# Raw weight buffers by phase of a two-layer trunk, and the attention's query and key preparation rearranged

**Trace summary.** One profiled execution on the slowest core, in us unless ns is written; L12 is line 12 of the kernel. 1 busy time (PEld: TensorE's weight loads), 2 busy tenths in 40 slices (PEclk: granted clock), 3 DMA queues, 4 the chain that ended last, 5 costly groups with the idle time before them and its releaser, 6 DMA issues.

```text
span 1688.8 us, 22182 instructions
## 1 busy us (share of the span) xinstructions
PE 1570.7 (93%) x7736; PEld 1315.8 (78%) x7736; DVE 1395.5 (83%) x1547; ACT 1065.1 (63%) x1290; POOL 75.8 (4%) x79
## 2 busy tenths in 40 slices
PE   3999888889998788899999999999999999999996
PEld 2997776678876577788888888888888888888885
DVE  5798677776776765898998998998998998998996
ACT  1564543443424422887887887887887887878873
POOL 0002350000000310000000000000000000000000
PEclk9899889999999897999999999999999999999998
DMA  8468219677695203799999999999999999999992
GB/s 322 127 204 317 77 57 318 216 271 247 242 338 173 100 1 150 258 369 344 360 360 353 348 372 354 348 368 343 362 370 339 365 358 344 365 365 345 362 365 106
DMA packets 146806, 480.69 MB, mean 285 GB/s; under 512 B 8874, under 2 KB 23488, under 8 KB 140608
## 3 DMA queue, kind: packets, MB, share of 16 engines
q1 hardware_dynamic: 142112, 478.69, 77.2%
q10 hardware_dynamic: 4640, 1.30, 0.3%
HBM read 478.92 MB, written 1.05 MB: 284 GB/s over the span
## 4 chain that ended last, share of the span: by engine, by line
PE 73%; DVE 10%; DMA 9%; ACT 4%; POOL 2%; issue 2%; SPq 0%; DVEq 0%; ACTq 0%
PE bank L587 58%; PE bank L650 4%; DMA raw<-in_ffn_w_in_dram 3%; DVE acc L446 2%; DVE wlo L432 2%; PE bank L566 2%; PE bank L896 2%; DMA raw<-in_ffn_w_out_dram 2%; ACT whi L420 2%; DMA raw<-in_ssd_w_in_dram 1%; DMA raw<-in_ada_w_dram 1%; DMA raw<-in_ssd_w_out_dram 1%; PE bank L555 1%; PE bank L505 1%; DMA double<-in_moe_w_in_dram 1%
## 5 line engine op out<-in xcount | busy, mean ns | idle before, releaser
L469 DVE TENSOR_TENSOR wlo<-double,whi 128x1024 fp32r<-128x1024 f32 x448 | 531.3, 1222 | 35.4 <-ACT whi L460 22.2
L460 ACT ACTIVATE whi<-double 128x1024 fp32r<-128x1024 f32 x448 | 465.3, 1060 | 82.2 <-PE bank L587 73.2
L587 PE MATMUL bank<-whi,xeTh 128*128 128x512 f32 x896 | 293.7, 397 | 4.5 <-DVE wlo L469 4.5
L587 PE MATMUL bank<-wlo,xeTh 128*128 128x512 f32 x896 | 287.7, 391 | 0.0
L587 PE MATMUL bank<-whi,xeTl 128*128 128x512 f32 x896 | 287.7, 391 | 0.0
L469 DVE TENSOR_TENSOR wlo<-more_raw,whi 128x1024 fp32r<-128x1024 f32 x224 | 267.1, 1222 | 16.0 <-ACT whi L460 8.3
L420 ACT ACTIVATE whi<-raw 128x1024 fp32r<-128x1024 f32 (+1 forms) x142 | 145.1, 1050 | 208.0 <-DMA raw<-in_ffn_w_in_dram 60.8
L460 ACT ACTIVATE whi<-more_raw 128x1024 fp32r<-128x1024 f32 x224 | 236.1, 1063 | 53.5 <-PE bank L587 52.0
L432 DVE TENSOR_TENSOR wlo<-raw,whi 128x1024 fp32r<-128x1024 f32 (+1 forms) x142 | 170.6, 1228 | 87.3 <-ACT whi L420 86.9
L587 PEld LDWEIGHTS bank<-whi,xeTl 128*128 128x128 f32 x896 | 168.6, 188 | 35.9
L587 PEld LDWEIGHTS bank<-wlo,xeTh 128*128 128x128 f32 x896 | 168.7, 188 | 35.5
(11 more groups left out here) (342 smaller groups left out, 1990.9 us busy)
## 6 DMA issues: line engine op xcount, KB each, us to landing
double<-in_moe_w_in_dram SPq DMA_DIRECT2D x80, 2048.0 KB, 7.8
more_raw<-in_moe_w_in_dram SPq DMA_DIRECT2D x32, 2048.0 KB, 7.7
double<-in_moe_w_out_dram SPq DMA_DIRECT2D x32, 2048.0 KB, 9.8
raw<-in_ada_w_dram SPq DMA_DIRECT2D x48, 1024.0 KB, 5.1
more_raw<-in_moe_w_out_dram SPq DMA_DIRECT2D x24, 2048.0 KB, 9.1
raw<-in_ffn_w_in_dram SPq DMA_DIRECT2D x22, 1024.0 KB, 6.8
raw<-in_ssd_w_in_dram SPq DMA_DIRECT2D x20, 1024.0 KB, 5.5
raw<-in_ffn_w_out_dram SPq DMA_DIRECT2D x11, 1024.0 KB, 6.7
```

The costliest lines, as they stand in the source:

```text
L460: act.activation(whi[:, p % SPLIT_SLOTS, :], moe_raw(j), ACT.Copy).then_inc(hi_ready, 1)
L469: dve.tensor_tensor(wlo[:, p % SPLIT_SLOTS, :], moe_raw(j), whi[:, p % SPLIT_SLOTS, :].bitcast(F32), ALU.subtract).then_inc(lo_ready, 1)
L587: last = pe.matmul(view, xx, ww[:, kk * width + c0:kk * width + c1], start=(k == 0 and i == 0), stop=(k == ktot - 1 and i == 2))
```

**Starting point.**

| | before |
|---|---|
| median of 3 runs | 1686.1 us (1684.44 to 1686.89) |
| profiled execution, its own time | 1690.6 us |
| its span | 1688.8 us |
| PE busy | 1570.7 us (93%) |
| VectorE (DVE) busy | 1395.5 us (83%) |
| ScalarE (ACT) busy | 1065.1 us (63%) |
| GpSimd (POOL) busy | 75.8 us (4%) |
| HBM read | 478.92 MB, 284 GB/s over the span |

**Task.**

```python
mod = c @ ada_w[i] + ada_b[i]                    # 6 x 1024 per layer
h = rms_norm(x, norm1_g[i]) * (1.0 + scale1) + shift1
# layer 0: z and conv columns of h @ ssd_w_in, the scan, then
y = y @ ssd_w_out                                # 2048 x 1024
y = (jax.nn.silu(gt) * up) @ ffn_w_out           # gt, up from h @ ffn_w_in, 1024 x 5632
# layer 1
lat = h @ mla_w_in
cq, ckv, k_pe = jnp.split(lat, [256, 512], axis=-1)
q = (rms_norm(cq, q_norm_g) @ w_uq).reshape(bsz, s, 8, 192)
kv = (rms_norm(ckv, kv_norm_g) @ w_ukv).reshape(bsz, s, 8, 256)
k_nope, v = jnp.split(kv, [128], axis=-1)
q_nope, q_pe = jnp.split(q, [128], axis=-1)
q_nope = rms_norm(q_nope, q_nope_g)
q_pe = rotary(rms_norm(q_pe, q_rope_g), positions)
k_nope = rms_norm(k_nope, k_nope_g)
k_pe = rotary(rms_norm(k_pe, k_rope_g)[:, :, None, :], positions)
sc = jnp.einsum("bqhd,bkhd->bhqk", q, k) * 192 ** -0.5    # q, k: nope and rope parts joined
p = softmax(where(mask, sc, -inf)); o = p @ v; y = o @ w_out
# then the experts: for each of 8, (silu(x_e @ w_gate) * (x_e @ w_up)) @ w_out
```

**Modification.** Nine more places for raw chunks are laid over memory that is free in a phase: two while the convolution and z columns are projected, three (over `hT`) during the mixer's output projection, four during the dense SwiGLU. A chunk goes to the place that becomes free first, and each place has its semaphore. The first use of a set waits until the tiles under it are done with. The experts' own buffers are not touched.

In the attention, the nope part of the queries is transposed unscaled, in the middle of the latents' products, and evacuated by ScalarE with its gain; the factor of each query row and head goes into the scale and the bias of the exponential, and the rope part is multiplied by the ratio of the two factors. GpSimd rotates the raw rope part with gained sines and cosines. Keys are squared, summed, scaled and transposed in two halves of four heads. The last sub-layer's gate product moves ahead of the attention's norm.

```diff
@@ -176,6 +180,11 @@
                                         ("xsT", [P, 2, 2, SEQ], F32)])
 
     XN2 = 229344 - arena - NB * D * 4
+
+    out_slots = [place(f"raw_h{i}", [P, CHUNK], at=hT_at + i * CHUNK * 4) for i in range(3)]
+    ffn_slots = [place(f"raw_ffn{i}", [P, CHUNK], at=arena + o) for i, o in enumerate((53248, 65536, 73728, 81920))]
+    z_slots = [place("raw_xn", [P, CHUNK], at=arena + YG),
+               place("raw_decay", [P, CHUNK], at=arena + 2 * NB * DI * 4 + 2 * GROUPS * SEQ * 4)]
 
     aTh, aTl, sil, act_nat = area(0, [("aTh", [P, FFN // P, SEQ], F32R), ("aTl", [P, FFN // P, SEQ], F32R),
                                       ("sil", [P, NB, TILE], F32), ("act_nat", [P, NB, TILE], F32)])
...
+
+    def chunk_of(piece):
+        return piece_chunk[piece]
+    raw_tiles = [raw[:, i, :] for i in range(RAW_SLOTS)] + [t[:, :] for t in z_slots + out_slots + ffn_slots]
+    Z_SET, OUT_SET, FFN_SET = range(3, 5), range(5, 8), range(8, 12)
+    z_from, z_to = chunk_of(first["conv"]), chunk_of(first["ssd_out"])
+    out_to, ffn_to = chunk_of(first["ffn_in"]), chunk_of(first["mla_in"])
+    held = {i: i - RAW_SLOTS for i in range(RAW_SLOTS)}
+    held.update({i: z_from - 1 for i in Z_SET})
+    held.update({i: z_to - 1 for i in OUT_SET})
+    held.update({i: out_to - 1 for i in FFN_SET})
+    slot_of, freed_by, landed_count, loads = [], [], [], [0] * len(raw_tiles)
+    for s in range(NS):
+        extra = Z_SET if z_from <= s < z_to else OUT_SET if z_to <= s < out_to else FFN_SET if out_to <= s < ffn_to else ()
+        i = min(list(range(RAW_SLOTS)) + list(extra), key=lambda i: held[i])
+        slot_of.append(i)
+        freed_by.append(held[i])
+        loads[i] += 1
+        landed_count.append(16 * loads[i])
+        held[i] = s
     first["moe"] = len(piece_chunk)
     MOE_TILES, MOE_K = ED // TILE, ED // P
...
@@ -755,6 +787,9 @@
                 wait_fill(tile_fill[k // 4])
             natural(first["ffn_out"] + k, pair(aTh, aTl), k, 1, FFN // P, D, wide_outs)
         last_two(first["ffn_out"] + FFN // P - 2, pair(aTh, aTl), FFN // P - 2, FFN // P, wide_outs)
+        mod(5, [0])
+        fills_at["acc_read"] = n.done[id(t_full)]
+        gate_products(5, 1, ybank)
 
 
         norm_to_T(xn2)
@@ -785,27 +821,23 @@
             for k in range(2):
                 natural(first[name] + m % 2 * 2 + k, pair(latTh, latTl, k_lat), k, 1, 2, width, outs,
                         free=free)
-        mod(5, [0])
-        fills_at["acc_read"] = n.done[id(t_full)]
-        pe.wait_ge(*n.next(dve_read))
-        gate_products(5, 1, ybank)
-        for i in range(MH // 2):
-            if i == 0:
-                pe.wait_ge(*n.next(q_ready))
-            transposes([q_nat[:, b, 2 * i + j, 0:NOPE] for j in range(2) for b in range(NB)])
-        for i in range(MH // 2):
-            if i == 0:
-                pe.wait_ge(*n.next(k_ready))
-            transposes([kv_nat[:, b, 2 * i + j, 0:NOPE] for j in range(2) for b in range(NB)])
+            if m == 2:
+                pe.wait_ge(*n.next(dve_read))
+                for i in range(MH // 2):
+                    transposes([q_nat[:, b, 2 * i + j, 0:NOPE] for j in range(2) for b in range(NB)])
         pe.wait_ge(*n.next(rope_ready))
         transposes([kz[:, b, j, :] for j in range(2) for b in range(NB)])
-        pe.wait_ge(*n.next(rope_ready))
-        for i in range(2):
-            transposes([qr[:, b, 4 * i + 2 * j:4 * i + 2 * j + 2, :].rearrange("p h d -> p (h d)") for j in range(2)
-                        for b in range(NB)])
+        for part in range(2):
+            pe.wait_ge(*n.next(k_ready))
+            for i in (2 * part, 2 * part + 1):
+                transposes([kv_nat[:, b, 2 * i + j, 0:NOPE] for j in range(2) for b in range(NB)])
+            if part == 0:
+                pe.wait_ge(*n.next(qr_ready))
+                for i in range(2):
+                    transposes([qr[:, b, 4 * i + 2 * j:4 * i + 2 * j + 2, :].rearrange("p h d -> p (h d)")
+                                for j in range(2) for b in range(NB)])
         pe.wait_ge(*n.next(act_read))
-        pe.wait_ge(*n.next(dve_read))
-        pe.wait_ge(gate_ready, 4)
+        pe.wait_ge(*n.next(dve_read, 2))
         wait_fill(n.done[id(t_full)])
         probs_fill = {}
         for step in range(-1, MH + 2):
...
+        def evacuate(dst, gain=1.0):
+            act.wait_ge(*n.next(t_full))
+            n.skip(t_drained, 1)
+            act.wait_ge(t_drained, n.count(t_full) - 1)
+            act.activation(dst, tb()[:, :].rearrange("p (h t) -> p h t", h=2), ACT.Copy, scale=gain).then_inc(
+                t_drained, 1)
         for m in range(4):
             name, width = ("mla_uq", 768) if m < 2 else ("mla_ukv", D)
             q = first[name] + m % 2 * 2 + 1
@@ -1194,21 +1236,31 @@
                 ins = act.activation(dst[:, m % 2 * width + a:m % 2 * width + b_], latent_banks(m, 0)[i][:, 0:b_ - a],
                                      ACT.Copy)
             ins.then_inc(*n.made(act_read))
+            copied = n.last()
+            if m == 1:
+                act.wait_ge(*copied)
+                act.wait_ge(*n.next(dve_read, 2))
+                act.activation(sq[:, :, :, :], q_nat[:, :, :, :], ACT.Square).then_inc(*n.made(sq_ready))
             if m == 2:
+                for i in range(MH // 2):
+                    evacuate(qnT[:, 2 * i:2 * i + 2, :], col(misc["q_nope"]))
                 act.wait_ge(*n.next(sqrt_in))
                 act.activation(hnorm[:, 0:32], hnorm[:, 0:32], ACT.Sqrt).then_inc(*n.made(sqrt_ready))
-            if m % 2:
-                act.wait_ge(*n.last())
-                act.wait_ge(*n.next(dve_read, 2))
-                if m == 1:
-                    act.activation(sq[:, :, :, :], q_nat[:, :, :, :], ACT.Square).then_inc(*n.made(sq_ready))
-                else:
-                    act.activation(sq[:, :, :, 0:NOPE], kv_nat[:, :, :, 0:NOPE], ACT.Square).then_inc(
-                        *n.made(sq_ready))
-                    copy_gates(ybank)
-                    act.wait_ge(*n.next(sqrt_in))
-                    act.activation(hnorm[:, 32:48], hnorm[:, 32:48], ACT.Sqrt).then_inc(*n.made(sqrt_ready))
-        skip_fills(1 + 11)
+            if m == 3:
+                evacuate(krT[:, :, :])
+            if m >= 2:
+                half = slice(MH // 2 * (m - 2), MH // 2 * (m - 1))
+                act.wait_ge(*copied)
+                act.wait_ge(*n.next(dve_read))
+                act.activation(sq[:, :, half, 0:NOPE], kv_nat[:, :, half, 0:NOPE], ACT.Square).then_inc(
+                    *n.made(sq_ready))
+                act.wait_ge(*n.next(sqrt_in))
+                act.activation(k_norm[:, :, half], k_norm[:, :, half], ACT.Sqrt).then_inc(*n.made(sqrt_ready))
+        skip_fills(2)
+        for i in range(2):
+            evacuate(qrT[:, 2 * i:2 * i + 2, :])
+        skip_fills(2)
+        act.wait_ge(factors_ready, 2)
         for step in range(MH + 3):
             if step == MH + 2:
                 act_split(act, at, first["mla_out"] + EARLY + 2)
@@ -1223,7 +1275,8 @@
                 act.wait_ge(*n.next(s_ready))
                 for b in range(NB):
                     ins = act.activation(scores[:, h % 2, b * P:(2 * b + 1) * P], bank[h % 2][:, b * P:(2 * b + 1) * P],
-                                         ACT.Exp, bias=sstat[:, h % 2, 2 + b:3 + b], scale=SCALE,
+                                         ACT.Exp, bias=sstat[:, h % 2, 2 + b:3 + b],
+                                         scale=hnorm[:, b * MH + h:b * MH + h + 1],
                                          accum_out=sstat[:, h % 2, 4 + b:5 + b])
                 ins.then_inc(*n.made(p_exp))
         skip_fills(MH)
...
+        bias_factor = small[:, 24:40].rearrange("p (b h) -> p b h", b=NB)
+
+        def q_factors():
+            dve.wait_ge(*n.next(sqrt_ready))
+            step(dve.reciprocal(hnorm[:, 16:32], hnorm[:, 16:32]))
+            step(dve.tensor_tensor(hnorm[:, 16:32], hnorm[:, 16:32], hnorm[:, 0:16], ALU.mult))
+            step(dve.reciprocal(hnorm[:, 0:16], hnorm[:, 0:16]))
+            dve.tensor_scalar(small[:, 24:40], hnorm[:, 0:16], -SCALE, None, ALU.mult)
+            dve.tensor_scalar(hnorm[:, 0:16], hnorm[:, 0:16], SCALE, None, ALU.mult).then_inc(*n.made(factors_ready))
+
+        def k_sums(part):
+            half = slice(MH // 2 * part, MH // 2 * (part + 1))
+            dve.wait_ge(*n.next(sq_ready))
+            step(dve.tensor_reduce(k_norm[:, :, half], sq[:, :, half, 0:NOPE], AX.X, ALU.add))
+            dve.tensor_scalar(k_norm[:, :, half], k_norm[:, :, half], 1.0 / NOPE, EPS, ALU.mult, ALU.add).then_inc(
+                *n.made(sqrt_in))
+
+        def k_scale(part):
+            half = slice(MH // 2 * part, MH // 2 * (part + 1))
+            dve.wait_ge(*n.next(sqrt_ready))
+            step(dve.reciprocal(k_norm[:, :, half], k_norm[:, :, half]))
+            dve.tensor_tensor(kv_nat[:, :, half, 0:NOPE], kv_nat[:, :, half, 0:NOPE],
```

(126 more changed lines are left out.)

**Predicted.** Ahead of the untouched experts, late raw chunk loads and the attention's head were taken to bound the kernel. 21 us plus 9, less 1 for the norm, gives 29 of 1686.1 us: 1657 us, range 1643 to 1671 in 8 of 10.

**Effect.** Faster: a run takes 1.7% less time than it did.

| | before | after |
|---|---|---|
| median, same chip | 1685.27 us (1682.07 to 1686.89, 4 runs) | 1654.88 us (1654.2 to 1663.27, 4 runs) |
| ratio, 95% interval | | 0.983 (0.9802 to 0.9859) |
| profiled execution, its own time | 1690.6 us | 1654.89 us |
| its span | 1688.8 us | 1653.1 us |

The kernel is 30.4 us faster. On another chip the same two kernels took 1659.25 and 1682.66 us, 23.4 us apart, ratio 0.9849 (0.9824 to 0.9875). Each kernel scatters by several us from run to run, and the profiled execution of before was 5.3 us above its median, so the 35.7 us between the two spans are more than the change's usual effect.

The account below looks back on a forecast made before the run.

Parts of the forecast that it names:

- The buffers, forecast at 21 us: Ahead of the experts: extra raw places save 21 us, about TensorE's 19.7 us wait plus a little stall hidden in busy time.
- 2 to 4 us in the z projection: Mixer's z projection: VectorE itself is busy 31.16 of 35 us, so more buffers give only 2 to 4 us.
- Chunks loaded ahead during the scan would take the loads off the output projection's path: Mixer's output projection, DMA at 92%: three more chunks loaded during the scan, DMA 6% busy, take loads off its path.
- 9 us saved ahead of the attention's first scores: Attention's head: GpSimd's rotation ends before the keys are there, scores start near 591 instead of 600.25 us, 9 us saved.
- The 9 us forecast for these steps: VectorE's half sums, half scalings, ratio and four key evacuations behind the last key copy: about 9 us by estimate.
- the last key copy, forecast some 1 us later: Attention's head: the last key copy comes some 1 us later, since ScalarE evacuates the queries first.
- The heads were taken as unchanged: Attention's heads, behind the first scores: the forecast's sum has no term for them.
- 1 us lost at the norm: Gate product, moved into the wait ahead of the norm's transposes: costs about 1 us there.
- The other side: VectorE's and ScalarE's in-order work sets the pace, keys over 10 us later: about 1690 us; slower by over 0.2%: 0.03.

**Why the forecast held, and which terms of it were off.**

The forecast was 1657 us, 29 us faster, with 1643 to 1671 us as its range; the kernel took 1654.88 us, 30.4 us faster, and 1659.25 us, 23.4 us faster, on a second chip.

**The main cause.** With three places for raw chunks of weights a load was issued only when VectorE had finished with an old chunk, and this round trip kept TensorE waiting in layer 0. Bandwidth was not the limit: in the SwiGLU's first product the loads came at 259 GB/s with three places and at 305 GB/s with more. The extra places, put alone into the old kernel, made it 20.5 us faster (1663.5 against 1684.0 us, 17 to 28 by the interval) and cut TensorE's wait for split weights from 19.7 to 1.7 us. The attention's part alone brought 3.6 us (1680.42 us), which its interval doesn't tell from nothing. In traces that differ by the extra places alone, layer 0 and the stretch to the latents' products took 501.4 us without and 473.5 with them. This piece of the chain of before, in the dense SwiGLU (start us, us, what), shows the round trip: VectorE's multiply of an adaLN chunk frees a place, only then its next load starts, and then ScalarE can split.

```profile
325.02 2.36 DVE acc L446
...
327.39 7.08 DMA raw<-in_ffn_w_in_dram
...
334.49 1.06 ACT whi L420
```

**The buffers, forecast at 21 us: right in cause, somewhat small by the traces.** The 21 us were TensorE's visible wait and a little stall hidden in its busy time. The total says 20.5, the traces 28 (35 against the profiled execution of before, which was a long one). Of these 28 us TensorE's idle time gave 19 (39.7 us without the places, 20.7 with them), and its busy time 9 (461.7 to 452.8 us), for the same products. This second part was sized too small. Some of it is stall, as matmul ends are modelled, but more goes with the granted clock. In the SwiGLU's first product, a stretch that gave 15.2 us, TensorE showed 144.63 us busy at a mean clock of 0.97 before and 138.74 us at 0.99 after: 3% of 154.5 us less 1% of 139.3 us is some 3 of the 5.9 us, by estimate. In two more traces with all the places (the places put alone into the old kernel, and the change with one wait moved) the same products showed 140.54 us at 0.98 and 137.74 us at 1.00. Ahead of the first fall of the clock in that stretch TensorE had been busy 7.22 of 10 us (346 to 356 us of before); that its waits brought the clock down was not tested.

**2 to 4 us in the z projection: held.** From the start of the first z product to that of the last it took 50.8 us before and 47.7 after, 3.1 us less; 50.6 and 51.1 us in two more traces with three places there, 47.7 in two more with all the extra ones. VectorE is busy 34.55 of 35 us there now, which fits the reading that it was the next limit; no run made it faster.

**Chunks loaded ahead during the scan would take the loads off the output projection's path: held.** The DMA engines were busy 17% of the time from 200 to 250 us, up from 6%, and the mixer's output projection, from first start to last, took 53.7 us before and 45.3 after. With three places there it took 50.3, 53.7 and 56.6 us in three traces, with the extra places 45.3 or 45.4 in four: here the stage scattered while loads held it up, and did not when they no longer did.

**9 us saved ahead of the attention's first scores: this step failed in size.** The way was right: GpSimd's rotation ended at 542.9 us, ahead of the keys, and VectorE's key steps set the start. The 9 us forecast for these steps were 9.7 (550.25 to 559.94). But the last key copy, forecast some 1 us later, ended 32.6 us after the latents' first product, 28.3 before: 4.3 us later. By the two chains most of it is two things. First, the square and the sum of the first key half now stand ahead of ScalarE's next piece, one after the other, and the key copy that they need comes behind the query sums. From the end of the query sums and that copy to the next piece it took 0.16 us before and 2.75 after, 2.6 us more. Second, two of the earlier pieces took 3.68 instead of 2.36 us, 1.3 us more, while GpSimd worked beside them: its own product took 2.24 instead of 1.30 us then. The Trainium skill, "SBUF — State Buffer", section "SBUF: two separate sides", says that the port pair that VectorE and GpSimd share is an exclusive lock, also for a VectorE operation with two SBUF inputs against a GpSimd operation that reads SBUF; the trace agrees, with the two pieces 1.3 us and the product 0.9 us longer. No run took either of the two away. So the scores started 5.9 us earlier, not 9.

**The heads were taken as unchanged: they lost 3.0 us** (29.5 against 26.5), so the attention's part gave 3, not 9. 1.3 us was the exponential's table load, which came to lie between the score maxima and the first exponential; with one wait moved up the heads took 28.1 us. The rest, 1.6 us, fits TensorE's clock, though no run changed that alone: in the 16.6 us before the first scores TensorE was busy 6.60 us and the granted clock was 0.61 on average, and the first score products ran at the lower of the two levels, 1.2 GHz. They took 0.77 and 1.06 us for what took 0.46 and 0.60 us before, and the first six groups 3.98 us in place of 2.04.

**1 us lost at the norm: it did not come.** The gate product filled the 5.1 us in which TensorE waited for the norm, and the stretch from the SwiGLU's second product to the latents got 1.0 us shorter (94.1 to 93.1) with the attention's part alone.

**The other side.** That in-order work of VectorE and ScalarE would delay the keys by over 10 us was real in kind and 4.3 us in size. That the total came out near, at 30.4 us for 29, is partly luck: by the traces the attention's shortfall of some 6 us and the buffers' excess cancelled in part, and on the second chip it was 23.4 us.

**What to carry to other kernels.**

Where a stream's loads are issued on release of a place and the consumer shows many short waits, count the places before the bandwidth. A fourth place in the ring gave 24 of the 28 us that rings of five, six and seven gave in these traces, and tiles that are dead in a phase paid for it. Before an in-order engine is given work earlier, list what then stands behind it: the square and half sum placed ahead of the last key copy took back part of what the new order should save. And price a stall by how long the same products take elsewhere, since an engine's busy time also holds the ends that are modelled and the time at a lower clock.

**What the runs showed of the hardware.**

- The place of a wait decided whether a table load was hidden. With two waits ahead of the exponential, the one for the maxima came before the load: it began at 565.06 us and took 1.28 us on the path. With the other of the two waits moved up it ran at 558.58 us, in idle time. The Trainium skill, "ScalarE: Activation LUTs", section "What ACT_TABLE_LOAD costs", has about 1283 ns for a load; the trace agrees.
- The same 32 products that gather the tokens ahead of the first expert took 3.82 us in the traces of before and after, 5.18 in that of the buffers alone and 6.35 with the wait moved. The stretch from the attention's output product to the first expert took 53 or 56 us, and its last 30 to 34 us had a mean granted clock of 0.71 or 0.72 (53 us), or 0.64 and 0.62 (56 us), with 2.4 GHz as 1. None of the changes touches it, so it adds up to 3 us of scatter to a total here.
